# Key and value cache loaded in pairs of tiles, and three pairs of keys fetched one stage earlier

## The chip, the cores and the metric

The kernel runs on one core of one Trainium2 chip. The metric is the device time in microseconds (us). The kernel before took 2480.87 us (median of three runs, 2476.73 to 2484.37).

## What is computed

One inference step of a small decoder with two trunk layers, for a prompt of 1024 tokens and for eight sample sequences of eight new tokens each; both share all weights. Layer 0 is attention, layer 1 a pooling mixer; each ends with a squared-ReLU MLP, and each sub-layer is `x + rms(f(rms(x)))`.

What matters here is the attention of the eight sample sequences. Each has its own cache of 2048 past positions, 8 heads of 64 (so 512 numbers, 2 KB, per position) for keys and the same for values, in float32, beside a small cache of 128 positions with 128 numbers for the other head group.

```python
BRANCHES = ((128, 1), (512, 4), (2048, 16))      # (window, dilation), merged by their denominators
idx = base + arange(t)[:, None] - dil * slot[None, :]
s = einsum('ntcgd,ntjcd->ntcgj', q, k[:, idx]) * hd ** -0.5 + bias     # bias = -slope * distance
o = softmax(s) @ v[:, idx]
```

Of the last 512 positions (near) all are read. Of the 1536 before them (far) only those at distance 0, 16, 32 ... from one of the eight new queries matter, which are the first 8 of every 16. So each sequence needs 768 far and 512 near positions: ten tiles of 128 positions for keys and ten for values.

## The kernel before, in words

The program is a row of stages that end in a barrier of all engines: input projection, prompt attention (`prompt_attention`), sample attention (`sample_attention`), output projection, and the trunk with both MLPs. Within a stage every engine has its own instruction list, in order, and the lists meet only at semaphores. SP issues all loads of the stages concerned, to one queue.

Prompt attention: SP issues only the three bias tables and the sinks (lines 779 to 783), at the start of the stage, and then has nothing to do until the stage ends.

Sample attention goes through the sequences b = 0 to 7. TensorE's list (lines 1315 to 1328) is, for each b:

- `turn_keys(b)`: each of the ten key tiles is transposed, 4 matmuls of 128x128 against the identity into one PSUM bank, and ACT and DVE in turn copy the bank to `sa_kT` (ring of three banks, shared with the transposed probabilities; one more entry is the small key tile `sa_ka`);
- `turn_outputs(b-2)`: two small transposes;
- `score(b)`: queries times transposed keys; its last matmuls are those of line 1275;
- `turn_probs(b-1)` and `multiply(b-1)`: the normalised probabilities of the sequence before are transposed, then multiplied with its values. Line 1300 is the first matmul of `multiply`. It stands behind the wait for all value loads of that sequence (line 1295), of which `sa_va` is issued last; the 88 matmuls of line 1305 follow.

DVE's list is, for each b: its share of the key copies, `o_take(b-2)`, its share of the copies of transposed probabilities, `softmax(b)` (bias and maximum), `o_copy(b-1)`, which waits for `multiply(b-1)`, and `normalise(b)` (lines 1181 to 1189), which waits for the exponentials of ACT. Key copies of b+1 come behind it.

SP's list is: keys of 0, the tables, then for b = 1 to 7 keys of b and values of b-1, and last the values of 7. The key buffer `sa_kb` holds one sequence: the load of tile t of sequence b waits until tile t of b-1 has been transposed. The value buffer `sa_vb` holds two sequences. A far tile and a near key tile is one DMA of 128 pieces of 2 KB; the four near value tiles are one DMA of 512 such pieces (line 1095).

A tile of 4 KB per partition, `core.junk`, is kept through the whole kernel; ACT writes the squares of the norms of the trunk there, and nobody reads them. In the trunk, `RS` is the place of `t_relu` and `t_square` (6 KB).

Of the kernel before, what the change touches and what calls it, by code (L numbers as in the profile page):

```python
# [17 lines left out]
F32 = mybir.dt.float32  # L18
F32R = mybir.dt.float32r
BF16 = mybir.dt.bfloat16  # L20
# [4 lines left out]
P = 128  # L25
D = 1024
# [12 lines left out]
PAST = 2048  # L39
# [8 lines left out]
FAR = PAST - 512  # L48
FAR_TILES = FAR // 2 // P
NEAR_TILES = 512 // P  # L50
# [28 lines left out]
def shape_constants():  # L79

    q = np.arange(P)[:, None]

    prompt_a = np.stack([window_bias(P + q - np.arange(2 * P), h) for h in range(NH)], 1)

    prompt_b = np.stack([branch_bias(SEQ - P + q - np.arange(SEQ), NH + h) for h in range(NH)], 1)

    prompt = np.concatenate([np.maximum(x * 8, NEG).reshape(P, -1) for x in (prompt_a, prompt_b)], 1)

    rows = np.empty((CT, P), np.int64)
    p = np.arange(P)  # L90
    for t in range(FAR_TILES):
        rows[t] = 16 * (16 * t + p // 8) + p % 8
    for t in range(NEAR_TILES):
        rows[FAR_TILES + t] = FAR + t * P + p

    sample_b = np.zeros((P, CT * P + NQ))
    sample_a = np.zeros((NH * NQ, P + NQ))
    new = np.arange(NQ)
    for h in range(NH):
        for i in range(NQ):  # L100
            sample_b[32 * (h // 2) + NQ * (h % 2) + i] = np.concatenate(
                [branch_bias(PAST + i - rows.ravel(), NH + h), branch_bias(i - new, NH + h)])
            sample_a[NQ * h + i] = np.concatenate([window_bias(P + i - p, h), window_bias(i - new, h)])

    pool = np.zeros((P, 4, 3, P), np.float32)
    pool_own = np.zeros((P, 4, NS), np.float32)
# [29 lines left out]

class Core:

    def __init__(self, nc, ctx):
        self.nc, self.ctx = nc, ctx
        self.stage_sems = []
        self.ps = ctx.enter_context(nc.psum_tensor("ps", [P, 8, 512], F32))
        self.identity = self.sb("identity", [P, P])
        self.minus_half = self.sb("minus_half", [P, 1])
        self.stats = self.sb("stats", [P, 10, NT])
        self.both = self.sb("both", [P, NS])
        self.junk = self.sb("junk", [P, 2, D], BF16)
        self.base = nc.sbuf_base  # L150
        self.next_stat = 0

# [461 lines left out]
                    last.then_inc(q_ready, 1)  # L614

def prompt_attention(core, qT, kaT, kbT, v, prompt_bias, sinks):

# [13 lines left out]
    with ExitStack() as mem:  # L632
# [143 lines left out]
        with nc.Block() as block:  # L776
            @block.sync
            def _(sp):
                sp.dma_start(bias[:, 0:NH * WA], prompt_bias[:, 0:NH * WA]).then_inc(tables_in[0], 16)
                sp.dma_start(sink_b[:], sinks.partition_broadcast(P)).then_inc(tables_in[0], 16)  # L780
                table_b = prompt_bias[:, NH * WA:].rearrange("p (h c) -> p h c", h=NH)
                for x, c in ((1, slice(WB - 2 * P, WB)), (2, slice(0, WB - 2 * P))):
                    sp.dma_start(bias_b[:, :, c], table_b[:, :, c]).then_inc(tables_in[x], 16)

            @block.gpsimd
            def _(pool):
# [176 lines left out]
                multiply(len(groups) - 1)  # L963

def sample_attention(core, qT, kaT, kbT, v, cache, sinks, bias_b, bias_a):

# [10 lines left out]
    OWN = W + P  # L978
    RING = 3
    with ExitStack() as mem:  # L980
        kb = core.sb("sa_kb", [P, CT, 512], F32, mem)
        vb = core.sb("sa_vb", [P, 2, CT, 512], F32, mem)
        ka = core.sb("sa_ka", [P, 2, P], F32, mem)
        va = core.sb("sa_va", [P, 2, P], F32, mem)
# [17 lines left out]
        rden = core.sb("sa_rden", [P, NB, 2], F32, mem)  # L1002
        o = core.sb("sa_o", [P, 2 * P], F32, mem)

        kb_in = [core.sem(f"sa_kb_in{t}") for t in range(CT)]
        ka_in = [core.sem(f"sa_ka_in{x}") for x in range(2)]
        v_in = [core.sem(f"sa_v_in{x}") for x in range(2)]
        tables_in = core.sem("sa_tables_in")
# [65 lines left out]
        with nc.Block() as block:  # L1074
            @block.sync
            def _(sp):
                def load_keys(b):
                    if b >= 2:
                        sp.wait_ge(keys_turned, KG * (b - 1))
                    sp.dma_start(ka[:, b % 2, :], cache["a_k"][b]).then_inc(ka_in[b % 2], 16)  # L1080
                    far = cache["b_k"][b].rearrange("(t m s) c -> t m s c", m=16, s=16)
                    for t in range(CT):
                        if b >= 1:
                            sp.wait_ge(keys_turned, KG * (b - 1) + t + 1)
                        src = far[t, :, 0:8, :] if t < FAR_TILES else \
                            cache["b_k"][b, FAR + (t - FAR_TILES) * P:FAR + (t - FAR_TILES + 1) * P, :]
                        sp.dma_start(kb[:, t, :], src).then_inc(kb_in[t], 16)

                def load_values(b):
                    if b >= 2:  # L1090
                        sp.wait_ge(multiplied, b - 1)
                    far = cache["b_v"][b].rearrange("(t m s) c -> t m s c", m=16, s=16)
                    for t in range(FAR_TILES):
                        sp.dma_start(vb[:, b % 2, t, :], far[t, :, 0:8, :]).then_inc(v_in[b % 2], 16)
                    sp.dma_start(vb[:, b % 2, FAR_TILES:CT, :],
                                 cache["b_v"][b, FAR:PAST, :].rearrange("(t p) c -> p t c", p=P)).then_inc(v_in[b % 2], 16)
                    sp.dma_start(va[:, b % 2, :], cache["a_v"][b]).then_inc(v_in[b % 2], 16)

                load_keys(0)
                sp.dma_start(table_b[:], bias_b).then_inc(tables_in, 16)  # L1100
                sp.dma_start(table_a[:], bias_a).then_inc(tables_in, 16)
                for h in range(NH):
                    sp.dma_start(sink[h * NQ:(h + 1) * NQ, :],
                                 sinks[h:h + 1].partition_broadcast(NQ)).then_inc(tables_in, 16)
                for b in range(1, NB):
                    load_keys(b)
                    load_values(b - 1)
                load_values(NB - 1)
# [131 lines left out]
            def _(pe):  # L1240
# [4 lines left out]
                def turn_keys(b):  # L1245
                    for t in range(KG):
                        n = at["key", b, t]
                        bank_free(n)
                        if t < CT:
                            pe.wait_ge(kb_in[t], 16 * (b + 1))  # L1250
                            for c in range(PAIRS):
                                last = nc.tensor.transpose(core.ps[:, bank(n), c * P:(c + 1) * P],
                                                           kb[:, t, c * P:(c + 1) * P], core.identity[:])
                        else:
                            pe.wait_ge(ka_in[b % 2], 16 * (b // 2 + 1))
                            last = nc.tensor.transpose(core.ps[:, bank(n), 0:P], ka[:, b % 2, :], core.identity[:])
# [35 lines left out]

                def multiply(b):

                    pe.wait_ge(v_in[b % 2], 16 * (FAR_TILES + 2) * (b // 2 + 1))
                    if b >= 1:
                        pe.wait_ge(o_taken, b)
                    for g in range(len(PG)):
# [512 lines left out]
def trunk(core, xT_hi, xT_lo, ins, gains, tables, x1, x3, outs):  # L1811
# [41 lines left out]
    slots = [rows[:, s, :] for s in range(4)] + [more_rows[:, s, :] for s in range(2)]  # L1853
    m0 = Mlp(core, "m0_", ins["mlp_w1"][0], ins["mlp_w2"][0], sb, xT_hi, xT_lo)
    m1 = Mlp(core, "m1_", ins["mlp_w1"][1], ins["mlp_w2"][1], sb, xT_hi, xT_lo)
    junk = [core.junk[:, s, :] for s in range(2)]
    post0 = Norm(core, "m0_post_", sb.raw[:, 0, :], junk[0])
    pre_pool = Norm(core, "pm_pre_", sb.raw[:, 1, :], junk[1])
    post_pool = Norm(core, "pm_post_", mix_gains[:, 0, :], junk[0])
# [429 lines left out]
def build(nc, ins, tables, outs, scratch):  # L2289
# [4 lines left out]
    with ExitStack() as ctx:  # L2294
# [4 lines left out]
        with ExitStack() as attention:  # L2299
            qT = core.sb("qT", [P, KT, TOK], F32, attention, side="right")  # L2300
            with ExitStack() as mem:
# [3 lines left out]
                with ExitStack() as inner:  # L2305
                    xT_hi, xT_lo = (core.sb(n, [P, KT, TOK], F32R, inner) for n in ("a_xT_hi", "a_xT_lo"))
                    in_project(core, (xp, xs), gains[0], ins["attn_w_in"], xT_hi, xT_lo, qT, kaT, kbT, v, outs)
                    core.end_stage()
                prompt_attention(core, qT, kaT, kbT, v, tables["prompt_bias"], ins["attn_sinks"])
                core.end_stage()  # L2310
                sample_attention(core, qT, kaT, kbT, v, {n: ins["cache_" + n] for n in ("a_k", "a_v", "b_k", "b_v")},
                                 ins["attn_sinks"], tables["sample_bias_b"], tables["sample_bias_a"])
                core.end_stage()
            assert nc.sbuf_base == core.base
            xT_hi, xT_lo = (core.sb(n, [P, KT, TOK], F32R) for n in ("m_xT_hi", "m_xT_lo"))
# [43 lines left out]
```

## Time and profile before

| | |
|---|---|
| median of the runs (range) | 2480.87 us (2476.73 to 2484.37) |
| time of the profiled execution | 2474.08 us |
| its span in the trace | 2472.0 us |
| TensorE busy, share of the span | 2321.7 us, 94% |
| DVE / ACT / POOL busy | 39% / 27% / 6% |
| moved by DMA in the whole program | 175.94 MB, mean 71 GB/s |
| mean granted clock of TensorE | 0.964 |

The profile shows one execution. Its span is the time from the first to the last recorded instruction; the 2 us beside it are launch and end. Sample attention lies from 479 to 649 us after the span's start.
### The profile page before, as it was taken

The page shows a single profiled execution, that of the slowest core. Times are in us where ns is not written, and L with a number is a line of the kernel's source. Part 1 is how long each engine was busy: PE and PEld are TensorE (multiplying, and loading weights), DVE is VectorE, ACT ScalarE, POOL GpSimd, SP SyncE. Part 2 cuts the span into 40 slices and gives each one's busy share as a digit, 9 for nine tenths or more (in the row PEclk, how much of TensorE's full clock was granted, in tenths as well). Part 3 has the DMA queues.
Part 4 walks back from the last instruction along what each step waited for, and adds up shares of the span by engine and source line. Part 5 has one row for each costly group of instructions (what it writes and reads, how often), then busy time and mean ns, then how long its engine had stood idle before and what let it go on. Part 6 is the DMA issues. An engine that isn't in the chain of part 4 may idle for free.

```text
span 2472.0 us, 34511 instructions
## 1 busy us (share of the span) xinstructions
PE 2321.7 (94%) x14141; PEld 2059.2 (83%) x14141; DVE 959.8 (39%) x1691; ACT 672.3 (27%) x1305; POOL 155.4 (6%) x200
## 2 busy tenths in 40 slices
PE   6999899877796999999999999998999999999997
PEld 6999766566576988989989988777898998998996
DVE  4200365444353332433433425346243343342336
ACT  4211576433232311311311303134131131130221
POOL 1000211000022000000000001222000000000002
PEclk9999899988798999999999999689999999999999
DMA  4230200299622210210201204023021120120123
GB/s 154 73 89 1 86 2 1 68 289 274 167 98 85 69 51 18 68 40 28 68 27 41 68 17 140 30 74 103 18 68 36 33 68 24 44 68 15 53 78 114
DMA packets 136801, 175.94 MB, mean 71 GB/s; under 512 B 15357, under 2 KB 95285, under 8 KB 136572
## 3 DMA queue, kind: packets, MB, share of 16 engines
q1 hardware_dynamic: 132668, 169.86, 22.5%
q10 hardware_dynamic: 4032, 4.65, 0.6%
q8 instruction: 73, 1.20, 0.2%
q14 instruction: 28, 0.23, 0.0%
HBM read 156.14 MB, written 18.58 MB: 71 GB/s over the span
## 4 chain that ended last, share of the span: by engine, by line
PE 65%; DVE 1%; issue 1%; ACT 0%; POOL 0%; DMA 0%; POOLq 0%; ACTq 0%; DVEq 0%
PE ps L1717 31%; PE ps L1737 30%; PE ps L2223 2%; PE ps L2240 1%; PE ps L1726 0%; DVE t_y L1504 0%; PE ps L2251 0%; DVE t_zn L1504 0%; DMA t_raw<-mlp_w 0%; ACT junk L1492 0%; POOL stats L222 0%; PE ps L1775 0%; DVE m_xT_lo L2134 0%; DVE t_y L1675 0%; DVE t_h_lo L1649 0%
## 5 line engine op out<-in xcount | busy, mean ns | idle before, releaser
L1737 PE MATMUL ps<-t_w_hi,t_h_hi 128*128 128x512 f32 x1152 | 452.0, 392 | 3.6 <-DVE t_h_hi L1652 2.2
L1675 DVE TENSOR_TENSOR t_y<-t_y,ps 128x512 f32<-128x512 f32 x288 | 197.4, 687 | 660.6 <-PE ps L1737 660.4
L1737 PE MATMUL ps<-t_w_lo,t_h_hi 128*128 128x512 f32 x1152 | 450.2, 391 | 0.0
L1737 PE MATMUL ps<-t_w_hi,t_h_lo 128*128 128x512 f32 x1024 | 400.1, 391 | 0.0
L1717 PE MATMUL ps<-m_xT_hi,t_w_hi 128*128 128x384 f32 x1512 | 334.1, 329 | 9.3 <-DVE t_w_lo L1636 9.3
L1717 PE MATMUL ps<-m_xT_hi,t_w_lo 128*128 128x384 f32 x1512 | 333.7, 328 | 0.0
L1717 PE MATMUL ps<-m_xT_lo,t_w_hi 128*128 128x384 f32 x1512 | 333.7, 328 | 0.0
L1606 ACT ACTIVATE t_relu<-ps 128x384 f32<-128x384 f32 (+1 forms) x192 | 87.9, 458 | 820.1 <-PE ps L1737 776.7
L1717 PEld LDWEIGHTS ps<-m_xT_hi,t_w_hi 128*128 128x128 f32 x1512 | 259.6, 188 | 10.8 <-DVE t_w_lo L1636 9.7
L1636 DVE TENSOR_TENSOR t_w_lo<-t_raw,t_w_hi 128x1024 fp32r<-128x1024 f32 x128 | 155.4, 1224 | 284.5 <-ACT t_w_hi L1594 284.0
L1737 PEld LDWEIGHTS ps<-t_w_hi,t_h_hi 128*128 128x128 f32 x1152 | 217.6, 189 | 52.4 <-DVE t_h_hi L1652 3.1
L1717 PEld LDWEIGHTS ps<-m_xT_hi,t_w_lo 128*128 128x128 f32 x1512 | 258.7, 188 | 0.0
L1717 PEld LDWEIGHTS ps<-m_xT_lo,t_w_hi 128*128 128x128 f32 x1512 | 258.6, 188 | 0.0
L1737 PEld LDWEIGHTS ps<-t_w_lo,t_h_hi 128*128 128x128 f32 x1152 | 217.7, 189 | 44.4
L1737 PEld LDWEIGHTS ps<-t_w_hi,t_h_lo 128*128 128x128 f32 x1024 | 193.4, 189 | 40.4
L1594 ACT ACTIVATE t_w_hi<-t_raw 128x1024 fp32r<-128x1024 f32 x128 | 133.7, 1057 | 313.6 <-DMA t_raw<-mlp_w 160.5
L220 POOL TENSOR_SCALAR stats<-stats 128x1 f32<-128x1 f32 x72 | 38.6, 536 | 1771.8 <-ACT junk L1492 1580.8
L1644 DVE TENSOR_TENSOR t_square<-t_relu 128x384 f32<-128x384 f32 (+1 forms) x192 | 101.6, 529 | 38.8 <-ACT t_relu L1606 38.8
L594 PE MATMUL ps<-in_w_hi,a_xT_hi 128*128 128x256 f32 x360 | 105.2, 292 | 1.5 <-DVE a_xT_lo L353 1.5
L594 PE MATMUL ps<-in_w_lo,a_xT_hi 128*128 128x256 f32 x360 | 102.7, 285 | 0.0
L594 PE MATMUL ps<-in_w_hi,a_xT_lo 128*128 128x256 f32 x360 | 102.6, 285 | 0.0
L1649 DVE TENSOR_TENSOR t_h_lo<-t_square,t_h_hi 128x384 fp32r<-128x384 f32 (+1 forms) x192 | 98.6, 514 | 7.3
(201 smaller groups left out, 2681.5 us busy)
## 6 DMA issues: line engine op xcount, KB each, us to landing
t_raw<-mlp_w SPq DMA_DIRECT2D x128, 512.0 KB, 4.1
sa_kb<-cache_b_k SPq DMA_DIRECT2D x80, 256.0 KB, 12.5
sa_vb<-cache_b_v SPq DMA_DIRECT2D x48, 256.0 KB, 12.9
sa_vb<-cache_b_v SPq DMA_DIRECT2D x8, 1024.0 KB, 15.1
in_raw<-attn_w_in SPq DMA_DIRECT2D x7, 1024.0 KB, 6.8
t_rows<-scratch_x SPq DMA_DIRECT2D x12, 512.0 KB, 5.6
qT<-x_prompt SPq DMA_DIRECT2D x8, 512.0 KB, 3.6
out_rows<-x_prompt SPq DMA_DIRECT2D x8, 512.0 KB, 3.4
```

The source lines that it names most:

```text
L220: nc.gpsimd.tensor_scalar(ms[:, col], ms[:, col], EPS, None, ALU.add).then_inc(shifted, 1)
L594: last = nc.tensor.matmul(core.ps[:, 6 + i % 2, 0:W], a[:, k, c:c + P], b[:, n % 2, k, :], start=(k == 0 and b is w_hi and a is xT_hi), st ...
L1594: self.nc.scalar.activation(self.split_into(n)[0], self.raw_view(n), ACT.Copy).then_inc(self.hi_done, 1)
L1606: nc.scalar.activation(sb.relu[:, n % 2, 0:w], self.core.ps[:, 3 * (i % 2) + j, 0:w], ACT.Relu).then_inc(self.relu_done, 1)
L1636: self.nc.vector.tensor_tensor(lo, self.raw_view(n), hi.bitcast(F32), ALU.subtract).then_inc(self.lo_done, 1)
L1644: nc.vector.tensor_tensor(sb.square[:, n % 2, 0:w], sb.relu[:, n % 2, 0:w], sb.relu[:, n % 2, 0:w], ALU.mult).then_inc(self.squared, 1)
L1649: op = nc.vector.tensor_tensor(sb.h_lo[:, i, c:c + prompt], sb.square[:, n % 2, 0:prompt], sb.h_hi[:, i, c:c + prompt].bitcast(F32), ALU.s ...
L1675: self.nc.vector.tensor_tensor(part, part, self.core.ps[:, 6 + n % 2, :], ALU.add).then_inc(self.part_added, 1)
L1717: mm = self.nc.tensor.matmul(out, a[:, k, :], b_[:, k, c], start=(k == 0 and x == 0), stop=(k == KT - 1 and x == 2))
L1737: mm = self.nc.tensor.matmul(self.core.ps[:, 6 + half, :], a[:, k, t * P:t * P + P], w[:, k, half * 512:(half + 1) * 512], start=(k == 0 a ...
L2223: op = nc.tensor.matmul(pooled_ps(q)[:, f, 0:rhs.shape[-1]], lhs, rhs, start=(j == 0), stop=(j == len(parts) - 1))
L2240: op = nc.tensor.matmul(z_of(q)[r, g * 256:(g + 1) * 256], yT[:, 2 * g + k, columns(q)], pool_w[:, 2 * g + k, :], start=(k == 0), stop=(k ...
```

## The change

Three things are done. Two tiles of the cache become one load: the positions are dealt out anew, so that each partition of a pair gets two neighbouring positions, 4 KB that lie together in memory, and the two tiles of a pair take the even and the odd ones. The bias table is built for the new order. The load of a key pair waits until both tiles of it have been transposed, and one semaphore tells of both. The values' near load becomes two pair loads; a sequence's values are six DMAs in place of eight. Second, the first three of the five key pairs of sequence 0 have a place of their own (`sa_kb_early`, 12 KB per partition, kept for the later sequences too), and their loads are issued in prompt attention, behind its bias tables. Third, the junk tile is placed at `RS` in the trunk.

```diff
+    for t in range(CT):
+        pair, second = divmod(t, 2)
+        if t < FAR_TILES:
+            rows[t] = 16 * (32 * pair + p // 4) + 2 * (p % 4) + second
+        else:
+            rows[t] = FAR + 2 * ((pair - FAR_TILES // 2) * P + p) + second
...
-        self.junk = self.sb("junk", [P, 2, D], BF16)
...
+class Keys:
+    EARLY = 3
+    def pair(self, x):
+        tiles = self.early[:, 2 * x:2 * x + 2, :] if x < self.EARLY else \
+            self.late[:, 2 * (x - self.EARLY):2 * (x - self.EARLY) + 2, :]
+        return tiles
+    def load(self, sp, b, x):
+        sp.dma_start(self.pair(x).rearrange("p e c -> p (e c)"), cache_pair(self.cache["b_k"], b, x)).then_inc(
+            self.arrived[x], 16)
+
+def cache_pair(cache, b, x):
+    if x < FAR_TILES // 2:
+        return cache[b].rearrange("(t m s e) c -> t m s (e c)", m=32, s=8, e=2)[x, :, 0:4, :]
+    first = FAR + (x - FAR_TILES // 2) * 2 * P
+    return cache[b, first:first + 2 * P, :].rearrange("(p e) c -> p (e c)", e=2)
...
                     sp.dma_start(bias_b[:, :, c], table_b[:, :, c]).then_inc(tables_in[x], 16)
+                for x in range(keys.EARLY):
+                    keys.load(sp, 0, x)
...
-                    for t in range(CT):
+                    for x in range(keys.EARLY if b == 0 else 0, CT // 2):
                         if b >= 1:
-                            sp.wait_ge(keys_turned, KG * (b - 1) + t + 1)
-                        src = far[t, :, 0:8, :] if t < FAR_TILES else \
-                            cache["b_k"][b, FAR + (t - FAR_TILES) * P:FAR + (t - FAR_TILES + 1) * P, :]
-                        sp.dma_start(kb[:, t, :], src).then_inc(kb_in[t], 16)
+                            sp.wait_ge(keys_turned, KG * (b - 1) + 2 * x + 2)
+                        keys.load(sp, b, x)
...
-                    for t in range(FAR_TILES):
-                        sp.dma_start(vb[:, b % 2, t, :], far[t, :, 0:8, :]).then_inc(v_in[b % 2], 16)
-                    sp.dma_start(vb[:, b % 2, FAR_TILES:CT, :],
-                                 cache["b_v"][b, FAR:PAST, :].rearrange("(t p) c -> p t c", p=P)).then_inc(v_in[b % 2], 16)
+                    for x in range(CT // 2):
+                        sp.dma_start(vb[:, b % 2, 2 * x:2 * x + 2, :].rearrange("p e c -> p (e c)"),
+                                     cache_pair(cache["b_v"], b, x)).then_inc(v_in[b % 2], 16)
...
-                            pe.wait_ge(kb_in[t], 16 * (b + 1))
+                            pe.wait_ge(keys.arrived[t // 2], 16 * (b + 1))
...
-                    pe.wait_ge(v_in[b % 2], 16 * (FAR_TILES + 2) * (b // 2 + 1))
+                    pe.wait_ge(v_in[b % 2], 16 * (CT // 2 + 1) * (b // 2 + 1))
...
-    junk = [core.junk[:, s, :] for s in range(2)]
+    junk_rows = core.at("t_junk", RS, [P, 2, D], BF16)
+    junk = [junk_rows[:, s, :] for s in range(2)]
```

## Rows read from the trace of the kernel before

**Rows 1.** The page, the span in 40 equal slices of 61.8 us each
```profile
PE   6999899877796999999999999998999999999997
DMA  4230200299622210210201204023021120120123
GB/s 154 73 89 1 86 2 1 68 289 274 167 98 85 69 51 18 68 40 28 68 27 41 68 17 140 30 74 103 18 68 36 33 68 24 44 68 15 53 78 114
```

**Rows 2.** Windows, most of sample attention: busy us per engine, TensorE clock, DMA share, GB/s
```profile
480.00:640.00 160.00, 117.41 (x1371) 91.51 (x1372) 75.05 (x233) 52.35 (x130) 2.07 (x12) 0.86 1.02 275
```

**Rows 3.** Waits of TensorE, 479 to 650 us: total us, times, longest
```profile
PE ps L1300 <- DMA sa_va<-cache_a_v: 17.9, 6, 5.0
PE ps L1252 <- DVE sa_kT L1050: 13.1, 7, 5.6
PE ps L1252 <- DMA sa_kb<-cache_b_k: 7.5, 5, 5.8
```

**Rows 4.** DMA issues of the page: times issued, KB each, median us to landing
```profile
sa_kb<-cache_b_k SPq DMA_DIRECT2D x80, 256.0 KB, 12.5
sa_vb<-cache_b_v SPq DMA_DIRECT2D x48, 256.0 KB, 12.9
sa_vb<-cache_b_v SPq DMA_DIRECT2D x8, 1024.0 KB, 15.1
out_rows<-attn_w_out SPq DMA_DIRECT2D x4, 512.0 KB, 3.5
pa_bias<-table_prompt_bias SPq DMA_DIRECT2D x1, 3072.0 KB, 16.6
sa_table_b<-table_sample_bias_b SPq DMA_DIRECT2D x1, 644.0 KB
```

**Rows 5.** Windows with other transfers, and prompt attention without any
```profile
276.00:280.00 4.00, 4.00 (x26) 2.46 (x26) 1.33 (x11) 2.89 (x15) 0.00 (x0) 0.50 1.03 401
487.60:490.60 3.00, 2.47 (x19) 1.71 (x17) 1.30 (x3) 1.20 (x2) 0.00 (x0) 1.00 1.05 395
668.00:684.00 16.00, 14.89 (x66) 12.01 (x64) 6.12 (x5) 5.73 (x7) 0.19 (x1) 1.00 0.65 224
280.00:479.00 199.00, 184.62 (x1916) 133.86 (x1916) 112.01 (x363) 134.36 (x350) 30.11 (x28) 0.99 0.02 8
```

**Rows 6.** Timeline of TensorE: start us, us, ..., [idle before <-releaser]
```profile
483.08 3.86 PE L1252 MATMUL ps<-identity,sa_kb 128*128 128x128 f32 x16 [5.76 <-DMA sa_kb<-cache_b_k]
...
494.85 0.23 PE L1275 MATMUL ps<-kaT,sa_q_a 128*64 128x8 f32 x2
...
511.27 0.23 PE L1275 MATMUL ps<-kaT,sa_q_a 128*64 128x8 f32 x2
...
514.18 2.39 PE L1305 MATMUL ps<-sa_vb,sa_pT 128*32 128x128 f32 x80
...
520.84 2.97 PE L1252 MATMUL ps<-identity,sa_kb 128*128 128x128 f32 x24 [1.29 <-DVE sa_kT L1050]
...
527.23 0.23 PE L1275 MATMUL ps<-kaT,sa_q_a 128*64 128x8 f32 x2
...
531.01 0.69 PE L1300 MATMUL ps<-sa_va,sa_pT_a 128*64 128x128 f32 x2 [1.84 <-DMA sa_va<-cache_a_v]
...
578.08 3.44 PE L1252 MATMUL ps<-identity,sa_kb 128*128 128x128 f32 x28 [1.44 <-DVE sa_kT L1050]
...
624.64 0.23 PE L1275 MATMUL ps<-kaT,sa_q_a 128*64 128x8 f32 x2
...
639.35 2.13 PE L1288 MATMUL ps<-identity,sa_pb 128*128 128x128 f32 x11 [1.17 <-DVE sa_pa L1189]
```

**Rows 7.** Timeline of DVE, the first key copy behind normalise(1)
```profile
520.11 1.27 DVE L1050 COPY sa_kT<-ps 128x512 f32<-128x512 f32 x2
```

**Rows 8.** Windows: the pause behind DVE in sequence 2, and behind two waits for values
```profile
518.20:520.84 2.64, 0.71 (x6) 0.42 (x5) 2.35 (x7) 1.12 (x3) 0.00 (x0) 1.00 1.07 282
530.80:534.00 3.20, 2.99 (x44) 2.53 (x48) 0.82 (x9) 2.27 (x8) 0.00 (x0) 0.50 1.05 300
568.60:575.00 6.40, 5.79 (x92) 4.88 (x92) 0.00 (x0) 2.50 (x9) 0.00 (x0) 0.50 1.05 262
```

More of the change, by code:

```diff
@@ L90, in shape_constants @@
     p = np.arange(P)
-    for t in range(FAR_TILES):
-        rows[t] = 16 * (16 * t + p // 8) + p % 8
-    for t in range(NEAR_TILES):
-        rows[FAR_TILES + t] = FAR + t * P + p
+    for t in range(CT):
[4 more added lines that the diff above has]
+            rows[t] = FAR + 2 * ((pair - FAR_TILES // 2) * P + p) + second
     sample_b = np.zeros((P, CT * P + NQ))
@@ L614, in _, with __init__, prompt_attention @@
                     last.then_inc(q_ready, 1)
-def prompt_attention(core, qT, kaT, kbT, v, prompt_bias, sinks):
+class Keys:
+    EARLY = 3
+    def __init__(self, core, cache, early):
+        self.cache, self.early, self.late = cache, early, None
+        self.arrived = [core.nc.alloc_semaphore(name=f"sa_kb_in{x}") for x in range(CT // 2)]
+    def pair(self, x):
[10 more added lines that the diff above has]
+    return cache[b, first:first + 2 * P, :].rearrange("(p e) c -> p (e c)", e=2)
+def prompt_attention(core, qT, kaT, kbT, v, prompt_bias, sinks, keys):
     nc = core.nc
@@ L963, in _, with sample_attention @@
                 multiply(len(groups) - 1)
-def sample_attention(core, qT, kaT, kbT, v, cache, sinks, bias_b, bias_a):
+def sample_attention(core, qT, kaT, kbT, v, cache, sinks, bias_b, bias_a, keys):
     nc = core.nc
@@ L980, in sample_attention @@
     with ExitStack() as mem:
-        kb = core.sb("sa_kb", [P, CT, 512], F32, mem)
+        keys.late = core.sb("sa_kb_late", [P, CT - 2 * keys.EARLY, 512], F32, mem)
         vb = core.sb("sa_vb", [P, 2, CT, 512], F32, mem)
@@ L1003, in sample_attention @@
         o = core.sb("sa_o", [P, 2 * P], F32, mem)
-        kb_in = [core.sem(f"sa_kb_in{t}") for t in range(CT)]
         ka_in = [core.sem(f"sa_ka_in{x}") for x in range(2)]
@@ L1080, in load_keys @@
                     sp.dma_start(ka[:, b % 2, :], cache["a_k"][b]).then_inc(ka_in[b % 2], 16)
-                    far = cache["b_k"][b].rearrange("(t m s) c -> t m s c", m=16, s=16)
-                    for t in range(CT):
+                    for x in range(keys.EARLY if b == 0 else 0, CT // 2):
                         if b >= 1:
-                            sp.wait_ge(keys_turned, KG * (b - 1) + t + 1)
-                        src = far[t, :, 0:8, :] if t < FAR_TILES else \
-                            cache["b_k"][b, FAR + (t - FAR_TILES) * P:FAR + (t - FAR_TILES + 1) * P, :]
-                        sp.dma_start(kb[:, t, :], src).then_inc(kb_in[t], 16)
+                            sp.wait_ge(keys_turned, KG * (b - 1) + 2 * x + 2)
+                        keys.load(sp, b, x)
                 def load_values(b):
@@ L1091, in load_values @@
                         sp.wait_ge(multiplied, b - 1)
-                    far = cache["b_v"][b].rearrange("(t m s) c -> t m s c", m=16, s=16)
-                    for t in range(FAR_TILES):
-                        sp.dma_start(vb[:, b % 2, t, :], far[t, :, 0:8, :]).then_inc(v_in[b % 2], 16)
-                    sp.dma_start(vb[:, b % 2, FAR_TILES:CT, :],
-                                 cache["b_v"][b, FAR:PAST, :].rearrange("(t p) c -> p t c", p=P)).then_inc(v_in[b % 2], 16)
+                    for x in range(CT // 2):
+                        sp.dma_start(vb[:, b % 2, 2 * x:2 * x + 2, :].rearrange("p e c -> p (e c)"),
+                                     cache_pair(cache["b_v"], b, x)).then_inc(v_in[b % 2], 16)
                     sp.dma_start(va[:, b % 2, :], cache["a_v"][b]).then_inc(v_in[b % 2], 16)
@@ L1249, in turn_keys @@
                         if t < CT:
-                            pe.wait_ge(kb_in[t], 16 * (b + 1))
+                            pe.wait_ge(keys.arrived[t // 2], 16 * (b + 1))
                             for c in range(PAIRS):
                                 last = nc.tensor.transpose(core.ps[:, bank(n), c * P:(c + 1) * P],
-                                                           kb[:, t, c * P:(c + 1) * P], core.identity[:])
+                                                           keys.pair(t // 2)[:, t % 2, c * P:(c + 1) * P],
+                                                           core.identity[:])
                         else:
@@ L2308, in build @@
                     core.end_stage()
-                prompt_attention(core, qT, kaT, kbT, v, tables["prompt_bias"], ins["attn_sinks"])
+                cache = {n: ins["cache_" + n] for n in ("a_k", "a_v", "b_k", "b_v")}
+                keys = Keys(core, cache, core.sb("sa_kb_early", [P, 2 * Keys.EARLY, 512], F32, mem))
+                prompt_attention(core, qT, kaT, kbT, v, tables["prompt_bias"], ins["attn_sinks"], keys)
                 core.end_stage()
-                sample_attention(core, qT, kaT, kbT, v, {n: ins["cache_" + n] for n in ("a_k", "a_v", "b_k", "b_v")},
-                                 ins["attn_sinks"], tables["sample_bias_b"], tables["sample_bias_a"])
+                sample_attention(core, qT, kaT, kbT, v, cache, ins["attn_sinks"], tables["sample_bias_b"],
+                                 tables["sample_bias_a"], keys)
                 core.end_stage()
```

## The prediction

> **What bounds the kernel now.** I read the page's 40 slices first. TensorE is at 9 tenths nearly everywhere, but slices 9 to 11 (494 to 680 us) are at 7, and in the first two of them the DMA engines are near full, at 289 and 274 GB/s, where the slices outside that stage move 154 at most [rows 1]. That is sample attention, the only stage whose DMA the change touches. The window over it says it in one line: in 160 us the DMA engines are full (share 1.02) at 275 GB/s, TensorE is busy for 117 us only, and its clock is 0.86 on average [rows 2]. So the stage moves 44 MB and is as long as its transfers. The waits of TensorE say the same from the other side: 17.9 us for the last value load, 7.5 us for keys, and 13.1 us behind DVE, which is no DMA matter [rows 3]. A key load lands 12.5 us after its issue, where a load of twice the size outside the stage takes 3.5 us: the rest is queue [rows 4].
>
> The wait costs more than itself. After an idle time TensorE is granted 0.50, and then multiplies at half speed: the 80 matmuls of `multiply(0)`, without a wait, took 2.39 us at clock 1.00 [rows 6]; at 568.6 to 575 us, behind a wait for values, 92 matmuls kept it busy 5.79 us at 0.50 [rows 8].
>
> **The transfers.** Bytes stay the same: ten tiles of 262 KB, keys and values, and 0.13 MB of small tiles, 5.37 MB per sequence. At 275 GB/s that is 19.5 us. What changes is the piece, 4 KB in place of 2 KB, and the number of DMAs, 12 in place of 19 per sequence. No row shows 4 KB pieces in a full queue alone. The nearest rows: the prompt's bias table (3 KB pieces) runs at 401 GB/s at share 1.03, the sample's bias table (5.2 KB pieces) at 395 at 1.05, and the output weights (4 KB pieces) at 224 at 0.65, which is 345 per full share [rows 5]; which loads these are is told by [rows 4]. The lower bound is the 275 GB/s of now, for nothing excludes that the piece is without effect; the upper is 401. I take 370, between the three rows nearest in size: 5.37 / 0.370 = 14.5 us per sequence.
>
> The Trainium skill ("DMA: Bandwidth & Descriptors", Specifications) puts the smallest transfer for line rate at 512 B. By that rule 2 KB pieces are already at line rate and pairing gives nothing; the sum would then be that of the second rival below. The rows speak against it here: full queues at 275 and at 395 to 401 GB/s stand in one trace.
>
> **What is late next.** With transfers of 14.5 us, a sequence is bounded by its chain through TensorE and DVE. One period of the trace shows it without any wait for DMA: from the end of `score(1)` to that of `score(2)`, 527.23 - 511.27 = 15.96 us [rows 6]. In it DVE has finished `normalise(1)` and takes the first key copy at 520.11, 8.84 us after `score(1)` [rows 7]; TensorE has transposed as far as the ring allows, waits the last 1.29 us, then turns the rest and scores. All periods to come have this same work, so 16.0 us is their floor, and 14.5 us of DMA fit in it; even 336 GB/s would (5.37 / 16.0).
>
> The clock takes back a part. The pause behind DVE in the clean period (TensorE busy 0.71 of 2.64 us) left it at 1.00; an unbroken wait of 1.84 us for values, in the next sequence, was followed by 3.2 us at 0.50 [rows 6, 8]. The two are near each other, and every new period has the pause of the first kind. I take it that three of the six periods fall; each costs half of 3.2 us, so 1.6, and 5 us in all. Bounds: 0 and, if all fall and stay twice as long as 568.6 to 575 shows, 6 x 3.2 = 19 us.
>
> **The sum**, in the order of the stage, from the ends of `score` (all [rows 6] unless said):
>
> - Start to `score(0)`: 483.08 to 494.85, now paced by arrivals. After, six tiles lie there and the other two pairs, issued at once (1.05 MB, 2.8 us, plus the 3.5 us of a bare landing [rows 4]), come by 486. The first three tiles go at the low clock, about 3 us (four took 3.86); the other seven take 3.44; the small tile, its copy and `score` 3.7. That ends at 493.2 in place of 495.0: -1.8 us. The first transposes can't start sooner, since they wait for DVE's query copies too.
> - `score(0)` to `score(1)`: 16.42 us, of which 5.6 us is the wait for DVE's softmax [rows 3]. No multiplication lies there; 0.
> - `score(1)` to `score(7)`: 624.64 - 511.27 = 113.4 us for six periods. After, 6 x 16.0 + 5 = 101: -12.5 us.
> - Tail: the last transposes of probabilities began at 639.35, 14.7 us after `score(7)`, as `multiply(6)` had waited 5.0 us for values [rows 3] and then run slowly. After, DVE is ready at 8.9 us, as in sequence 1 [rows 7]: -5.8 us. What follows stays: TensorE has again stood idle, so the low clock of that end is kept.
>
> Together -20.1 us. By the profiled execution, 2474.1 - 20 = 2454; the median of the runs lies 6.8 us above that execution, and the comparison is with the median: 2480.9 - 20 = 2461 us.
>
> **Edits that I cost at nothing.** The three early loads: SP issues nothing between its bias tables and 479 us, the DMA share there is 0.02 [rows 5], and they are queued behind the tables, so no reader of these waits longer. 1.6 MB take 4 us of 190. Without that cover they would cost what they save, 5.7 us at 275 GB/s. The coarser release: the load of a pair waits for one tile more, about 0.5 us (3.44 us for seven tiles), and the first tile of a pair waits for the second's bytes. Behind the waiting load stand in SP's list the other key pairs and the values of the sequence before; all land 8 us or more before `multiply` reads them, since 1.5 us of DMA per period are to spare and the value buffer holds two sequences. Bounds 0 and the third rival's price. SP's own time falls with the DMAs issued. TensorE's, ACT's and DVE's instructions are as many and as large as before. The junk tile's new place adds no semaphore, and its writers are the same ACT instructions: 0 on both sides, as addresses alone change. Output projection and trunk start from the same barrier in the same state: they only shift.
>
> **Rivals.**
> 1. *The clock stays up.* No period falls to 0.50. For: the one clean period has none. Against: a wait of 1.84 us was enough for a fall, and the pause holds 1.9 us of idle time, though in two pieces [rows 8]. -25 us: 2456.
> 2. *The rate stays near 275 GB/s*, because the engines spend their time per byte, or on these addresses, and not per piece. Then only the 1.57 MB fetched early leave the stage: -5.7 us, 2475. At 300 GB/s it would be about -13 (40 MB less 8%, and the same 5.7, less some clock). For: both loads of now, 256 KB and 1 MB, have 2 KB pieces, so nothing in the stage shows the piece's part by itself. Against: [rows 5].
> 3. *The other sign: the single key buffer starves the queue.* If pair x can be fetched only when both its tiles are turned, and the queue behind it is empty, the DMA engines stand still for up to a tile's turn, 0.9 us at the pace of now, five times in each of seven sequences: +31 us, less the 5.7: +26, 2507. It decides from the point where the queue's backlog, 12.5 us to landing against 3.5 bare [rows 4], has shrunk below one tile's time while the rate is still under 336 GB/s. Against: slow transfers are just what keeps the backlog.
>
> **How the numbers follow.** Forecast 0.60; rival 1 0.20; rival 2 0.14; rival 3 0.06. The forecast's own range is 2455 to 2468 (two to six falls of the clock, rate 330 up). Under 0.3% (7.4 us) this kernel's measurement can't tell from no change. Forecast and rival 1 are faster by more, 0.80; rival 2 sits inside, 0.14; rival 3 outside on the other side, 0.06. The range for 8 in 10 goes from 2451 (rival 1 with the scatter of a median) to 2474 (the edge of rival 2).
>
> **What would show it.** In the trace after: GB/s at full DMA share in the stage near 370, and a mean share clearly under 1, for each sequence has a pause of the queue; if the share stays at 1.0, rival 2. The wait of line 1300 for `sa_va` gone (17.9 us to under 2), that of line 1252 for DVE grown from 13 towards 18 us; time between the rows of line 1275 16 to 17.5 us each; landing of a pair well under 12 us. Transposes of sequence 0 without waits for `sa_kb`. The stage's length 150 us in place of 170. If SP's waits for turned keys grow while the DMA share falls and TensorE still waits for data, it is rival 3. A change in output projection or trunk of more than 2 us would prove my zero for the junk tile wrong.

## The result and the profile after

The changed kernel takes 2457.49 us (median of four, 2453.73 to 2461.72), the kernel before 2481.67 us beside it: ratio 0.9905, 95% interval 0.9882 to 0.9928. That is 24 us less, where 20 were forecast, and within the range. Every ratio in this document is taken against the kernel before as it was measured beside that run. The experiments ran on several chips, so small differences of medians between them mean less than the ratios. The profiled execution took 2458.35 us with a span of 2456.3 us, 15.7 less than before's; why the spans differ by less than the medians is told below.

The window from the end of `score(0)` to that of `score(7)`, for [rows 2] (columns as there):

```profile
497.00:617.00 120.00, 95.06 (x1201) 77.00 (x1193) 63.61 (x185) 44.70 (x113) 2.07 (x12) 0.91 0.89 322
```

The DMA engines are no longer full (0.89), they move 322 GB/s in place of 275, and TensorE's clock is 0.91 in place of 0.86. The waits of TensorE, for [rows 3] (total us, times, longest):

```profile
PE ps L1276 <- DVE sa_kT L1079: 17.6, 7, 6.2
PE ps L1276 <- DVE sa_q_b L1244: 5.6, 1, 5.6
PE ps L1325 <- DVE sa_pT_a L1084: 2.6, 5, 0.6
PE ps L1325 <- ACT sa_pT_a L1149: 1.5, 3, 0.5
```

Line 1276 was 1252, line 1325 was 1300. Every wait for a DMA is gone; what is left hangs on DVE, and it has grown from 13.1 to 17.6 us. The issues, for [rows 4] (times issued, KB each, median us to landing):

```profile
sa_vb<-cache_b_v SPq DMA_DIRECT2D x40, 512.0 KB, 8.0
sa_kb_early<-cache_b_k SPq DMA_DIRECT2D x24, 512.0 KB, 4.9
sa_kb_late<-cache_b_k SPq DMA_DIRECT2D x16, 512.0 KB, 5.6
```

A pair lands 5 to 8 us after its issue, where one tile took 12.5. Last the timeline of TensorE, for [rows 6]:

```profile
486.84 5.38 PE L1276 MATMUL ps<-identity,sa_kb_early 128*128 128x128 f32 x24 [5.57 <-DVE sa_q_b L1244]
...
497.61 0.23 PE L1300 MATMUL ps<-kaT,sa_q_a 128*64 128x8 f32 x2
...
513.98 0.23 PE L1300 MATMUL ps<-kaT,sa_q_a 128*64 128x8 f32 x2
...
523.55 1.09 PE L1276 MATMUL ps<-identity,sa_kb_early 128*128 128x128 f32 x8 [1.29 <-DVE sa_kT L1079]
...
529.94 0.23 PE L1300 MATMUL ps<-kaT,sa_q_a 128*64 128x8 f32 x2
...
539.51 2.26 PE L1276 MATMUL ps<-identity,sa_kb_early 128*128 128x128 f32 x12 [2.52 <-DVE sa_kT L1079]
...
547.79 0.23 PE L1300 MATMUL ps<-kaT,sa_q_a 128*64 128x8 f32 x2
...
616.92 0.23 PE L1300 MATMUL ps<-kaT,sa_q_a 128*64 128x8 f32 x2
...
625.89 2.61 PE L1313 MATMUL ps<-identity,sa_pb 128*128 128x128 f32 x11 [2.31 <-DVE sa_pa L1213]
...
634.78 0.27 PE L1337 MATMUL ps<-identity,sa_o 64*128 64x64 f32 x1
```

The reader is to see the distance of the rows of line 1300, the ends of `score`: 16.37, then 15.96, then 17.85 us, where the transposes behind the pause of 2.52 us run slowly.

### The profile page after: what moved, and what is told of

Its sections match the earlier page's. It is cut to its first block, busy times and chain, and to the rows that moved or that the text cites. A ratio compares the mean times of both kernels' runs of the same rounds, so it can differ in the third digit from the quotient of the medians.

```text
span 2456.3 us, 34455 instructions
## 1 busy us (share of the span) xinstructions
PE 2315.9 (94%) x14141; PEld 2057.7 (84%) x14141; DVE 960.4 (39%) x1691; ACT 671.7 (27%) x1305; POOL 155.5 (6%) x200
## 2 busy tenths in 40 slices
DMA packets 125665, 175.94 MB, mean 72 GB/s; under 512 B 14461, under 2 KB 94389, under 8 KB 125436
## 4 chain that ended last, share of the span: by engine, by line
PE 66%; DVE 1%; issue 1%; ACT 0%; POOL 0%; DMA 0%; POOLq 0%; ACTq 0%; DVEq 0%
PE ps L1742 31%; PE ps L1762 30%; PE ps L2249 2%; PE ps L2266 1%; PE ps L1751 0%; DVE t_y L1529 0%; PE ps L2277 0%; DVE t_zn L1529 0%; DMA t_raw<-mlp_w 0%; ACT t_junk L1517 0%; POOL stats L223 0%; PE ps L1800 0%; DVE m_xT_lo L2160 0%; DVE t_y L1700 0%; DVE t_h_lo L1674 0%
```

## The experiments

Where a run's stage is told by the ends of `score`, they are the rows of that line in its trace.

**Each half alone: `pairs_no_early`.** The early loads are issued in sample attention:

```diff
-                for x in range(keys.EARLY):
-                    keys.load(sp, 0, x)
...
-                    for x in range(keys.EARLY if b == 0 else 0, CT // 2):
+                    for x in range(CT // 2):
```

> The changed kernel, but the first three key pairs of sequence 0 are issued at the start of sample attention, as the others. Theory: the gain is the pairing's; the early loads only spare TensorE the arrivals of sequence 0, where it waits for DVE's query copies in any case. Expected 1 to 2 us slower than the changed kernel (ratio to before 0.991 to 0.992), all of it between the first transpose and the end of score(0): 12 us in place of 10.8. Prompt attention, which was 4 us longer in the changed kernel's trace (216.7 against 212.4 us), is as long as there, since it was a matter of when the clock came back (4 us of chance). Rival: the early loads hold up prompt attention's start by that 4 us; then prompt attention is 212.4 us here and the kernel 2 to 3 us faster than the changed one. Second rival: the early loads carry a part like their bytes at the old rate, 5.7 us; then 0.993 or more.

Measured: 2458.13 us, ratio 0.9901 (0.9871 to 0.9931). By time it can't be told from the changed kernel. Its trace puts a size to the early loads: from the stage's first DMA issue to the end of `score(0)` 15.5 us (479.45 to 494.96), against 14.6 with them. The periods (the times from one end of `score` to the next) are the same. With the pairs there, prefetching is worth about 1 us in the trace. One thing came out otherwise than expected: prompt attention took 212.8 us here and not 216.7. More on this below.

**`early_single`.** Six tiles early, but every load a tile in the old pattern:

```diff
-        sp.dma_start(self.pair(x).rearrange("p e c -> p (e c)"), cache_pair(self.cache["b_k"], b, x)).then_inc(
-            self.arrived[x], 16)
+        for e in range(2):
+            sp.dma_start(self.pair(x)[:, e, :], cache_tile(self.cache["b_k"], b, 2 * x + e)).then_inc(
+                self.arrived[x], 16)
```

> The other half alone: six key tiles of sequence 0 are fetched during prompt attention, but every load is a tile of its own of 2 KB pieces as in the kernel before (the release of the key buffer stays in pairs, two loads issued at each). Theory: the stage stays bound by transfers at 275 GB/s; only 1.57 MB leave it, so -5.7 us at most (ratio 0.998), DMA share 1.0 in the stage, line of the first value matmul waits about 15 us in all. Rival A: the rate was not the matter, and the early start alone gives more than 10 us (0.995 or less). Rival B, the release in pairs starves the queue: DMA share falls under 0.95 while TensorE still waits for data, and the time is that of before or longer.

Measured: ratio 0.9974 (0.9950 to 0.9999), 6.5 us of 2480. Waits for values are back (12.3 us in four), and from 500 to 600 us the DMA share is 1.06 at 281 GB/s. That fits the theory that bytes fetched ahead count at the stage's rate where transfers bound it (5.7 us), but the interval goes from 0.2 to 12 us, so the size isn't shown. Where transfers don't bound the stage, as in the run above, the same bytes count about 1 us. The release in pairs starved nothing (rival 3 of the prediction): the DMA engines stayed full.

**What made the rate: `pairs_2k` and `halves_4k`.** The first keeps 512 KB per DMA in 2 KB pieces, the second has 4 KB pieces and two DMAs of 64 partitions per pair (only the main lines are shown; values are loaded in the same way as keys):

```diff
+    return cache[b, 256 * x:256 * x + 256, :].rearrange("(e p) c -> p e c", e=2)
```

```diff
+        for half in range(2):
+            rows = slice(64 * half, 64 * half + 64)
+            sp.dma_start(self.pair(x)[rows].rearrange("p e c -> p (e c)"),
+                         cache_pair(self.cache["b_k"], b, x, half)).then_inc(self.arrived[x], 16)
```

> The changed kernel with as many DMAs of the same 512 KB, each in 2 KB pieces in place of 4 KB. It loads positions 0 to 1279 in their order, two tiles per DMA, in place of the wanted positions, so that the access pattern can be written; far positions are therefore other data. Theory that the piece makes the rate: about 280 GB/s per full DMA share, periods between scores 18 to 20 us from the third on, waits for values back at 15 us or more, ratio about 0.998. Rival that the number of DMAs makes it (12 in place of 19 per sequence): over 340 GB/s, periods 16 to 17.9 us, ratio 0.990 as the changed kernel. In between (310 GB/s) both count.

> The changed kernel with 4 KB pieces, but each pair loaded by two DMAs of 64 partitions and 256 KB (22 DMAs per sequence, more than before). Theory that the piece makes the rate: 370 GB/s per full share stays within 5%, periods 16 to 17.9 us, ratio 0.990 to 0.992. Rival that the number of DMAs makes it: rate back at 280 to 300, periods 18 us and more, ratio 0.996 or more. SP's own issue time is about 0.6 us each, 13 us per sequence, so it stays under a period of 16 us but near it.

Measured: `pairs_2k` 0.9902 (0.9870 to 0.9934), as fast as the changed kernel, with 2 KB pieces (135,905 packets in the program against 125,665); `halves_4k` 1.0047 (1.0024 to 1.0069), slower than the kernel before, with 4 KB pieces. In `halves_4k` TensorE waits 29.9 us for the last value load. So a 4 KB piece is neither needed for the rate nor enough for it, though the prediction's rate rests on it. Neither run is clean, however: `pairs_2k` reads rows that lie together, so that it also has no far pattern any more, and `halves_4k` also writes 64 partitions per DMA. I overlooked both, took the number of DMAs for the cause and measured it by itself.

**`dma_sizes`: bursts of plain loads.** In prompt attention, where the DMA engines are idle; the first of four bursts is shown:

```diff
+                burst(24, 1, lambda n, x, s: sp.dma_start(
+                    slots[:, x, :], src[n % 8, 128 * x:128 * x + 128, :]).then_inc(s, 16))
...
```

> The changed kernel with four bursts of extra key loads in prompt attention, where the DMA engines are idle, each 6.3 MB into the early key buffer, the next burst only after the last has landed: (1) 24 DMAs of 256 KB, 2 KB pieces, 128 partitions; (2) 12 DMAs of 512 KB, 2 KB pieces; (3) 12 DMAs of 512 KB, 4 KB pieces; (4) 24 DMAs of 256 KB, 4 KB pieces, 64 partitions. 1.5 MB are in flight at a time. Theory now (a price per DMA of about 0.4 us of the whole queue, the size of a piece nearly free): 0.93 us per DMA in (1), about 1.5 in (2) and 1.45 in (3), 1.1 in (4), so 22, 18, 17 and 26 us. Rival (a price per piece): (2) as long as (1), 22 us, and (3) and (4) both 17. Second rival (it is the addresses or the stage's other work, not the DMAs): all four within 10% of one another.

The windows inside the four bursts, in their order (us, us, TensorE clock, DMA share, GB/s):

```profile
286.00:300.00 14.00, 1.00 0.95 316
308.00:322.00 14.00, 1.00 0.94 328
330.00:344.00 14.00, 1.00 0.92 326
352.00:376.00 24.00, 1.00 1.04 229
```

Only 1.5 MB may be in flight, so the share is under 1 at times; per full share (GB/s divided by the share) it is 333, 349, 354 and 220 GB/s. The first falls against my theory: tiles of 256 KB and 2 KB pieces, but of 128 rows that lie together, reach nearly the rate of pairs. Twice the size of a DMA gives 5% (333 to 349), twice the piece 1% (349 to 354); so the number of DMAs is not the cause either. The fourth is slow as `halves_4k` is: 64 partitions per DMA. What was left is the pattern of the far tile, and the trace of before, asked again with short windows, shows it: twice in each sequence, for two to three us, the queue runs fast, and between them slow.

```profile
536.00:538.00 2.00, 1.00 1.05 342
539.00:545.00 6.00, 1.00 1.05 267
546.00:547.50 1.50, 1.00 1.11 380
548.50:554.50 6.00, 0.72 1.06 265
```

Near keys and near values are 1 MB each per sequence, far keys and far values 1.5 MB each, and in the queue they alternate. That the fast stretches are the near loads is read from this order and these amounts; the windows don't name the loads. I hadn't looked at the stage this closely before I predicted; the fast stretches were there to be seen.

**`dma_groups`: seven patterns.** `burst(groups, rows, pitch)` loads so many groups of so many rows, each group `pitch` rows behind the last; with `pair=True` a row is a double row of 4 KB:

```diff
+                burst(16, 8, 16)
+                burst(32, 4, 8, pair=True)
+                burst(32, 4, 8)
+                burst(16, 8, 9)
+                burst(16, 8, 16, pair=True)
+                burst(64, 2, 4)
+                burst(128, 1, 2)
```

> The changed kernel with seven bursts of extra key loads in prompt attention, 4.7 MB each, 1.5 MB in flight, each behind the landing of the last. They differ in how the rows of one DMA lie in memory; all write 128 partitions: (1) 16 groups of 8 rows, every 16th, the far tile of the kernel before; (2) 32 groups of 4 double rows of 4 KB, the far pair of the change; (3) 32 groups of 4 rows, every 8th, 256 KB, 2 KB pieces; (4) 16 groups of 8, every 9th, so nearly contiguous; (5) 16 groups of 8 double rows, 4 KB pieces, 512 KB; (6) 64 groups of 2, every 4th; (7) 128 single rows, every 2nd. The plain tile of 128 rows ran at 340 GB/s per full share, and the stage before alternates in its trace between 385 GB/s (near loads) and 250 to 290 (far loads). Theory: it is the outermost dimension of the access pattern, 16 groups of 8, that is slow; then (1), (4) and (5) run at 265 to 290 per full share, (2), (3), (6) and (7) at 340 to 400. Rival, the piece: (2) and (5) fast, the others slow. Rival, the gaps in memory: (4) alone as fast as the plain tile, (1), (3), (6), (7) slow alike.

```profile
286.00:298.00 12.00, 1.00 1.03 287
308.00:316.00 8.00, 1.00 0.85 293
324.00:336.00 12.00, 1.00 0.97 318
344.00:356.00 12.00, 1.00 0.96 278
362.00:378.00 16.00, 1.00 1.04 244
386.00:398.00 12.00, 1.00 0.89 272
404.00:416.00 12.00, 1.00 0.95 315
```

Per full share: 16 groups of 8 rows run at 279, 290 (gaps nearly closed) and 235 (4 KB pieces); 32 groups of 4 at 345 (4 KB) and 328 (2 KB); 64 groups of 2 at 306; single rows with gaps at 332. What parts fast from slow is the grouping: all three patterns in groups of 8 are slow, and those in groups of 4 and single rows are fast. It is no steady order by the number of groups, since 64 groups of 2 (306) lie below 32 groups of 4 (328). The gaps in memory matter little (290 against 279, 332 against 333 for the plain tile), and the larger piece made the slow pattern no faster. Not all came as forecast: the 64 groups, forecast at 340 or more, lie between, (3) and (7) are a little under 340, and (5) is slower than the 265 that was its lower bound.

**In the stage: `before_4_of_8`.** The kernel before with one change, shown for the keys and made for the values too:

```diff
-    far = cache["b_k"][b].rearrange("(t m s) c -> t m s c", m=16, s=16)
-    src = far[t, :, 0:8, :]
+    far = cache["b_k"][b].rearrange("(t m s) c -> t m s c", m=32, s=8)
+    src = far[t, :, 0:4, :]
```

> The kernel before, nothing paired and nothing early, 19 DMAs per sequence with 2 KB pieces; only the far tiles, keys and values, take 4 rows of every 8 (32 groups of 4) in place of 8 of every 16 (16 groups of 8). Same bytes, pieces and DMAs; the far positions are therefore other data. Theory that the grouping set the rate: the stage loses its waits for values, DMA over 340 GB/s per full share, periods 16 to 18 us, ratio 0.991 as the changed kernel. Rival that pieces or DMAs set it: as the kernel before, 275 GB/s, ratio 1.000.

Measured: 2457.57 us, ratio 0.9892 (0.9850 to 0.9934), as large a gain as that of the whole change, with single tiles, 2 KB pieces, 19 DMAs per sequence and nothing early. TensorE waits for no values any more, and 17.6 us for DVE's key copies, as in the changed kernel. From 500 to 600 us:

```profile
500.00:600.00 100.00, 80.96 (x1082) 65.25 (x1086) 55.10 (x159) 37.52 (x94) 2.06 (x12) 0.93 0.97 339
```

Its seven periods are 16.29, 15.97, 17.83, 15.96, 17.84, 15.97 and 17.84 us. This form reads other positions than the wanted ones, the first 4 of every 8 in place of the first 8 of every 16. Pairing neighbours is what turns the wanted ones into 32 groups of 4. Whether single tiles could be read in fours in another way wasn't tried.

**Is the stage free of its transfers: `few_values`.** From sequence 2 on only one value pair of five is loaded:

```diff
-                    for x in range(CT // 2):
+                    for x in range(CT // 2 if b < 2 else 1):
...
-                    pe.wait_ge(v_in[b % 2], 16 * (CT // 2 + 1) * (b // 2 + 1))
+                    pe.wait_ge(v_in[b % 2], 16 * (CT // 2 + 1 + 2 * (b // 2)))
```

> The changed kernel, but of the values of sequences 2 to 7 only the first of five pairs is loaded (the others are multiplied with what the buffer holds from the sequence two before). 40% of a sequence's bytes less. Theory that the changed stage is bound by the chain of TensorE and DVE: no change, periods 15.96 and 17.8 us as before, ratio 0.990. Rival that transfers still set it: periods under 15 us and 10 us or more gained.

Measured: ratio 0.9905 (0.9878 to 0.9931), the changed kernel's. From 500 to 600 us the queue is far from full, and the end of `score(7)` lies where it was, at 616.80 against 616.92 us:

```profile
500.00:600.00 100.00, 78.94 (x994) 63.85 (x995) 52.23 (x152) 38.23 (x97) 1.72 (x10) 0.91 0.70 235
616.80 0.23 PE L1300 MATMUL ps<-kaT,sa_q_a 128*64 128x8 f32 x2
```

Between, single periods differ by up to 1.5 us, because one fall of the clock lies in another sequence. The changed stage is bound by its chain of TensorE and DVE.

**What the pause costs: `fill_pause`.** `fill` transposes the identity into a free piece of PSUM bank 3:

```diff
+                        if t == RING and b >= 2:
+                            pe.wait_ge(o_copied, b - 1)
+                            fill(16)
```

> The changed kernel with 16 useless transposes of the identity (1.8 us) behind the third key tile of sequences 2 to 7, where TensorE pauses behind DVE. Theory: three periods of 17.8 us are longer than the others of 15.96 because the unbroken pause of 2.5 us in them drops the clock; filled, they too take 16.0 us: -5.5 us against the changed kernel, ratio to before 0.988, clock 1.00 in all windows from score(1) to score(7). Rival: the clock has no part and the long periods are long by the chain itself; then nothing is gained, or 2 us are lost for each filling that reaches past the pause.

Measured: 2448.23 us, ratio 0.9876 (0.9853 to 0.9899). The clock is 1.00 throughout:

```profile
510.00:606.00 96.00, 87.61 (x1188) 71.42 (x1190) 56.16 (x165) 39.26 (x99) 2.07 (x12) 1.00 0.93 338
```

The long periods went from 17.85 to 16.35 us, the short ones stayed at 15.97. So useless work on TensorE saves 1.5 us where the pause is 2.5 us unbroken. The 0.4 us by which these periods still exceed the short ones is not the clock's. Over the six periods to `score(7)` the trace is 6.0 us shorter than the changed kernel's (96.9 against 102.9); 1.5 us of this is a fourth fall of the clock which that one had by chance. Which periods are long is no chance: a sequence brings 15 entries to the ring, an odd number, so ACT and DVE take the first key tile in turn. Where it is ACT's, the pause is in two parts (0.64 and 1.29 us); where it is DVE's, which must normalise first, it is one of 2.52 us.

**`dve_first` and `dve_first_warm`.** DVE copies its share of the next sequence's first two key entries ahead of `normalise(b)` and leaves them out of its later list; the second kernel also fills two idle times of TensorE, 20 at the stage's start and 22 ahead of the second to last transposes of outputs:

```diff
+                    if b < NB - 1:
+                        copies("key", b + 1, 2)
                     if b < NB:
                         normalise(b)
...
+                    if b == NB - 2:
+                        fill(22)
...
+                fill(20)
                 pe.wait_ge(q_ready, 2 * PAIRS)
```

> The changed kernel, with DVE copying its share of the first two key entries of the next sequence before it normalises this one, in the 1.05 us in which it waits for ACT's exponentials, and not behind. Theory that the pause of TensorE, in the chain over DVE, is what sets the period: it shrinks to under 1 us, the periods fall to 14.9 to 15.5 us with the clock at 1.00, 8 to 14 us less than the changed kernel, ratio 0.985. The transfers (14.5 to 15 us per sequence) are then nearly the bound. Rival: the copy delays the normalising, whose end sets score(b+1) by another way, and the periods stay at 16.

> The version with DVE's early key copies, and two fillings with useless transposes where TensorE stood idle at the low clock: 20 at the start of the stage, 22 ahead of the last transposes of probabilities. Theory that these idle times cost by the clock alone: sequence 0 is transposed at full clock (-1 to -2 us), the tail from score(7) to the last matmul takes 17 in place of 18.5 us; -3 us against the version without, ratio to before 0.986. Rival: the fillings end after what they waited for and delay it: 0 or +1 us.

Measured for `dve_first`: 2448.06 us, ratio 0.9877 (0.9854 to 0.9900), no other than `fill_pause` by time, and less gain than the 0.985 forecast. In the stage it did what was expected: periods of 14.9 to 15.4 us, waits for DVE's key copies 8.6 us in place of 17.6, and the clock at 1.00 from `score(1)` to `score(7)`:

```profile
508.00:600.00 92.00, 79.76 (x1108) 62.03 (x1108) 56.00 (x165) 39.20 (x99) 2.07 (x12) 1.00 0.95 354
```

The profiled execution took 2442.60 us, 5 us less than the median. Why the other runs show less of this gain stays open.

With the fillings: 2439.43 us, ratio 0.9817 (0.9782 to 0.9853), the fastest version here, 18 us under the changed kernel's median. From `score(7)` to the last transposes of outputs it takes 15.2 us in place of 18.1, and from the stage's start to `score(0)` 12.1 in place of 13.7, of which the next period gives 0.8 back. The whole stage is 3.9 us shorter in the traces (136.2 against 140.1 us), near the 3 us forecast. The medians lie 8.6 us apart; they come from different chips, and what the traces don't account for of that I can't attribute.

## Why the prediction was right, and where not

- *That the transfers bound the stage, and the chain of TensorE and DVE is next*: shown by `before_4_of_8`, where a faster queue alone takes the waits for values away, and by `few_values`, where fewer bytes change nothing any more.
- *The rate, 370 GB/s*: right in size (322 at share 0.89 is 362), wrong in cause. The step that failed is "what changes is the piece, 4 KB in place of 2 KB, and the number of DMAs": neither does more than some 5% of it (349 against 333 and 354 against 349 in `dma_sizes`, 345 against 328 in `dma_groups`). What made the rate is the grouping of the far rows, 32 groups of 4 in place of 16 of 8. The nearest rows had larger pieces, but they also had no groups of 8 rows, and I compared them by the piece alone. That the number came out near 370 was luck: the change happened to alter the grouping too. Had it paired tiles in groups of 8, the far loads would by my estimate from the fifth burst of `dma_groups` have run at 235 GB/s, slower than before the change. The Trainium skill's 512 B ("DMA: Bandwidth & Descriptors", Specifications) is not contradicted by the runs: 2 KB pieces do run at 328 to 333 GB/s in another grouping. It was right of the piece, and the second rival built on it was wrong, because the pairing changed a third thing. That rival's -13 us at 300 GB/s isn't fully worked out either: its two terms give 12.1 + 5.7 = 17.8 us, and the rest it gives to the clock without a price.
- *The terms*: first transpose to `score(0)` 11.77 to 10.77 us (-1.0; forecast -1.8: the clock stayed at 0.50 for 5.6 us, some six tiles, where three were counted). `score(0)` to `score(1)` 16.42 to 16.37 us (0). `score(1)` to `score(7)` 113.4 to 102.9 (-10.4; forecast -12.5 with 101). Tail from `score(7)` to the start of the last transposes of probabilities 14.71 to 8.97 (-5.7; forecast -5.8). Together -17 of -20 in the traces, which are one execution each.
- *The falls of the clock*: taken as three of six by chance. Four fell: the three whose first key tile is DVE's, by design, and one more (17.50 us, to `score(6)`); such an extra one is in some traces (`pairs_no_early`, `few_values`) and not in others (`before_4_of_8`). A fall costs 1.5 to 1.9 us; 1.6 was taken. So six periods took 7 us more than six of 16.0, where 5 were allowed. That it is chance was wrong for three of the four, and the sum came near with a wrong reason.
- *Early loads at nothing*: sample attention began 3.9 us later in the after trace (483.05 against 479.10 us), since prompt attention took 216.7 in place of 212.4 us. The window 280 to 290 us has the clock at 0.50, before at 0.75. It isn't the traffic by itself: in `dma_sizes` and `dma_groups`, with 25 and 33 MB more moved there from the same moment on, the clock in that window is 0.76 and 0.73 and prompt attention takes 212.6 us. Of ten traces with early loads three have 216.7, of the three without none. So the two lengths come and go, and the trace's 15.7 us and the medians' 24 us are not to be held against each other finely. That they have nothing to do with the change is likely, not shown.
- *Junk tile, later stages*: output projection and trunk took 1.9 us less in the after trace, within the 2 us I allowed.

What stays open is why groups of 8 are slow.
## What to carry to other kernels

When a transfer is slow, compare it with fast ones by every dimension of its access pattern, not by the piece alone, and cut the stage's window short enough to see single kinds of load: the answer stood in the trace of before. A fetch ahead is worth at most about its bytes at the stage's rate while transfers bound the stage, and nearly nothing once they don't. Where engines take entries of a ring in turn and the count per round is odd, look which of them is late: the pause behind it costs itself and then the clock.

## What the hardware showed that I had not expected

- Same bytes and same 2 KB pieces to 128 partitions: 279 GB/s per full share in 16 groups of 8 rows, 328 in 32 groups of 4; with 4 KB pieces in groups of 8 only 235. In the stage the first difference was worth 1% of the program.
- Loads of 64 partitions, 256 KB, 4 KB pieces: 220 GB/s per full share, though the queue was full.
- Useless matmuls made the kernel faster: 96 transposes of the identity saved 4 to 5 us in three periods, as the clock stayed at 1.00; the other three periods didn't change.
